# Expert routing cut into eleven parts with expert steps between them, and an earlier residual norm

**Trace summary.** How to read it: one execution, slowest core, us unless ns; L and a number is a source line. 1 busy time by engine, 2 the same in 40 slices (tenths; PEclk the granted TensorE clock), 3 DMA queues, 4 the chain that set the end, 5 groups by cost and what they waited for, 6 DMA issues and landing times. The chain is left out here.

```text
span 2801.5 us, 28688 instructions
## 1 busy us (share of the span) xinstructions
PE 2309.9 (82%) x11556; PEld 1910.3 (68%) x11556; DVE 1663.2 (59%) x2386; ACT 570.1 (20%) x1060; POOL 738.8 (26%) x553
## 2 busy tenths in 40 slices
PE   7999999999678878896998668959996886167778
PEld 6888888888566667795887557948886776023333
DVE  1233321275888875674667677756776778675552
ACT  0422221213222221111023210310342121010101
POOL 1000000011422232302324443103353323434441
PEclk9999999999898899998999879979998998589998
DMA  4421214466877667965999989749999897779996
GB/s 182 157 91 61 91 53 195 173 256 243 327 300 291 260 252 322 378 232 216 386 412 414 392 333 420 302 160 380 409 386 370 337 409 275 292 317 422 381 422 232
DMA packets 95475, 807.75 MB, mean 288 GB/s; under 512 B 10544, under 2 KB 10608, under 8 KB 11760
## 3 DMA queue, kind: packets, MB, share of 16 engines
q0 software_dynamic: 73728, 536.90, 48.3%
q1 hardware_dynamic: 21616, 269.01, 24.5%
HBM read 797.48 MB, written 8.39 MB: 288 GB/s over the span
## 5 line engine op out<-in xcount | busy, mean ns | idle before, releaser
L1938 DVE CUSTOM_DVE_ANT_0 UR<-UR,X 128x2048 f32<-128x2048 f32 x256 | 587.4, 2297 | 307.2 <-DMA UR<-in_peer_u,idx 288.6
L678 POOL DMA_INDIRECT VR<-in_peer_v,idx x256 | 369.6, 1444 | 1150.5 <-DVE VR L1962 928.3
L678 POOL DMA_INDIRECT UR<-in_peer_u,idx x256 | 358.3, 1399 | 879.5 <-DVE gate L1928 567.5
L1962 DVE SCALAR_TENSOR_TENSOR VR<-VR,coef 128x2048 f32<-128x2048 f32 x186 | 437.2, 2350 | 144.4 <-DMA VR<-in_peer_v,idx 141.1
L1155 PE MATMUL acc<-VR,diag 128*128 128x512 f32 x512 | 244.3, 626 | 161.0 <-DMA VR<-in_peer_v,idx 132.6
L1155 PEld LDWEIGHTS acc<-VR,diag 128*128 128x128 f32 x512 | 97.9, 199 | 302.6 <-issue 246.4
L798 PE MATMUL acc<-XT,W 128*128 128x256 f32 x1024 | 264.0, 404 | 0.0
L725 PE MATMUL banks<-XT,W 128*128 128x256 f32 x1152 | 253.5, 382 | 0.6 <-DMA W<-in_sb_chunks 0.6
L733 PE MATMUL banks<-W,MIX 128*128 128x256 f32 x1032 | 233.8, 389 | 23.3 <-DMA W<-in_out_chunks 16.8
L725 PEld LDWEIGHTS banks<-XT,W 128*128 128x128 f32 x1152 | 219.7, 191 | 34.0 <-issue 4.2
L733 PEld LDWEIGHTS banks<-W,MIX 128*128 128x128 f32 x1032 | 200.5, 195 | 56.1 <-issue 27.8
(11 more groups left out here) (346 smaller groups left out, 2802.5 us busy)
## 6 DMA issues: line engine op xcount, KB each, us to landing
W<-in_gdn_chunks SPq DMA_DIRECT2D x28, 2048.0 KB, 8.6
W<-in_sb_chunks SPq DMA_DIRECT2D x28, 2048.0 KB, 11.8
W<-in_out_chunks SPq DMA_DIRECT2D x32, 1536.0 KB, 10.2
W<-in_query_chunks SPq DMA_DIRECT2D x24, 2048.0 KB, 8.6
W<-in_kv_chunks SPq DMA_DIRECT2D x8, 2048.0 KB, 8.1
X<-in_x SPq DMA_DIRECT2D x3, 2048.0 KB, 11.8
R<-in_wide_norms SPq DMA_DIRECT2D x4, 1024.0 KB, 8.7
UR<-in_peer_u,idx POOLq DMA_INDIRECT x256, 11.4
```

The costliest lines, as they stand in the source:

```text
L678: pool.indirect_dma_start(ring[:, n % RING, :], None, rows, bass.IndirectOffsetOnAxis(idx[:, u % 2, t, s:s + 1], 0)).then_inc(landed[n % R ...
L1938: dve.tensor_tensor_reduce(a, a, X[:, TU * UNITS[u][1] + k // SLOTS, :], 1.0, 0.0, ALU.mult, ALU.add, hdot[:, gi, k % GROUP:k % GROUP + 1] ...
L1962: dve.scalar_tensor_tensor(out=a, in0=a, scalar=c, in1=VR[:, m % RING, :], op0=ALU.mult, op1=ALU.add).then_inc(v_freed[m % RING], 1)
```

**Timings so far.**

- time, median of 3 (range): 2800.88 us (2793.78 to 2801.52)
- profiled execution: its own time, its span: 2803.47 us, 2801.5 us
- TensorE busy: 2309.9 us, 82%
- VectorE busy: 1663.2 us, 59%
- GpSimd busy: 738.8 us, 26%
- DMA: 807.75 MB, mean 288 GB/s; 536.90 MB of it gathered rows
- last dense matmul of unit 3 ends: 2361 us
- first routing of unit 3 on VectorE: 2329.02 to 2349.38 us
- second routing of unit 1 on VectorE begins: 1242.06 us
- normalized rows of unit 0's residual on VectorE: 1316.92 us, for 2.98 us
- memory projection of layer 1 on TensorE ends: 1296.6 us

**Computes.**

```python
def peer(x, w_q, sub_keys, u_tab, v_tab):
    ...
    s = jnp.einsum('thpc,pnc->thpn', qry, sub_keys.astype(f32))
    sv, si = lax.top_k(s, PEER_HALF_TOPK)                       # 16 of 128, twice per head
    cand = (sv[:, :, 0, :, None] + sv[:, :, 1, None, :]).reshape(...)
    cv, ci = lax.top_k(cand, PEER_TOPK)                         # 8 of 256 per head, 4 heads
    expert = (i1 * PEER_NKEYS + i2).reshape(T, PEER_HEADS * PEER_TOPK)
    gate = jax.nn.softmax(cv, axis=-1).reshape(T, PEER_HEADS * PEER_TOPK)
    ...
        h = jnp.einsum('td,ted->te', xb, u_tab[eb])
        act = (jax.nn.gelu(h.astype(f32), approximate=False) * gb).astype(x.dtype)
        return jnp.einsum('te,ted->td', act, v_tab[eb])

for i in range(DEPTH):
    ...
    x = layer_norm(DN_ALPHA * x + y, ln_mix_g[i], ln_mix_b[i])
    f = peer(x, peer_w_q[i], peer_keys[i], peer_u[i], peer_v[i])
    x = layer_norm(DN_ALPHA * x + f, ln_ffn_g[i], ln_ffn_b[i])
```

**Modification.** The routing becomes a generator that yields eleven times, the last time when the indices are made; the gates come behind. At every yield VectorE does some expert steps: beside the first tile the steps of unit u-1 from `HELD_FROM` to `BESIDE_FIRST`, beside the second tile the first 16 steps (eight dots) of unit u itself, or steps 16 to 26 for the last unit. `routed` is now signalled when the indices are made, ahead of the gates. Between the two routings of units 1 and 2 stand the remaining steps of unit u-1 and its residual norm; for unit 1 that norm stood behind the second routing. For the last unit, the first eight dots of unit 3 alternate with the last eight value steps of unit 2 between the tiles, and GpSimd gathers these rows in pairs. The plan that spreads the steps over the dense part starts at step 16 instead of 0. The first part that takes indices and replaces maxima is cut into two halves of heads; its instructions stay.

```diff
-    RESIDUAL_WITH_MEMORY, RESIDUAL_BESIDE_QUERIES = 1, 2
+    RESIDUAL_BESIDE_QUERIES = (1, 2)
...
-    ROWS_IN = ({}, {"proj": 26, "mix": 61, "memory": 5, "out": 22, "back": 5},
-               {"proj": 33, "mix": 50, "memory": 6, "out": 24, "back": 6},
-               {"proj": 28, "mix": 47, "memory": 6, "out": 23, "back": 5})
+    ROWS_IN = ({}, {"proj": 20, "mix": 60, "memory": 5, "out": 22, "back": 5},
+               {"proj": 26, "mix": 50, "memory": 6, "out": 24, "back": 6},
+               {"proj": 22, "mix": 47, "memory": 6, "out": 23, "back": 5})
     HELD_FROM = (0, 130, 130, 118)
-    BETWEEN_TILES = (8, 130)
+    BESIDE_FIRST = (0, 144, 144, 128)
+    BEGUN = 2 * GROUP
     ROUTED_AT = 26
...
-        scale = rows_by[HELD_FROM[u]] / sum(ROWS_IN[u].values())
+        scale = (rows_by[HELD_FROM[u]] - rows_by[BEGUN]) / sum(ROWS_IN[u].values())
...
             for u in range(len(UNITS)):
-                for k in range(SLOT_COUNT + GROUP):
+                last = u == len(UNITS) - 1
+                for k in range(GROUP if last else 0, SLOT_COUNT + GROUP):
+                    if k >= SLOT_COUNT and u == len(UNITS) - 2:
+                        if k == SLOT_COUNT:
+                            pool.wait_ge(routed, TU * (u + 1) + 1)
+                        gather(UR, u_rows, u_landed, u + 1, k - SLOT_COUNT)
...
-                if u == RESIDUAL_WITH_MEMORY:
-                    memory_kv(UNITS[u + 1][0], beside=u)
-                    norm(1, u - 1)
                 if u + 1 < len(UNITS):
+                    if UNITS[u + 1][1] == 0:
+                        memory_kv(UNITS[u + 1][0])
                     next_turned(u + 1)
...
             def between_tiles(u):
 
-                if u < 2:
-                    experts.until(max(u - 1, 0), BETWEEN_TILES[u])
-                else:
+                if u in RESIDUAL_BESIDE_QUERIES:
                     experts.rest(u - 1)
-                if u == RESIDUAL_BESIDE_QUERIES:
                     norm_start(1, u - 1)
                     hat(1, u - 1)
-
-            def queries(u, tiles=range(TU)):
+                elif u == len(UNITS) - 1:
+                    for k in range(GROUP):
+                        experts.until(u, 2 * k + 1)
+                        experts.until(u - 1, 2 * (SLOT_COUNT + k + 1))
+                    experts.rest(u - 1)
+
+            def queries(u):
+
+                for t in range(TU):
+                    if t:
+                        between_tiles(u)
+                        unit, lo, hi = u, (BEGUN if u == len(UNITS) - 1 else 0), (ROUTED_AT if u == len(UNITS) - 1 else BEGUN)
+                    else:
+                        unit, lo, hi = u - 1, HELD_FROM[u], BESIDE_FIRST[u]
+                    for i, _ in enumerate(routing(u, t)):
+                        if unit >= 0:
+                            experts.until(unit, lo + (hi - lo) * (i + 1) // PARTS)
+
+            PARTS = 11
...
-                queries(u, range(TU) if u + 1 < len(UNITS) else (0,))
-                if u == RESIDUAL_WITH_MEMORY:
-                    experts.rest(u - 1)
-                    norm_start(1, u - 1)
-                    hat(1, u - 1)
+                queries(u)
             last_unit = len(UNITS) - 1
-            between_tiles(last_unit)
-            experts.until(last_unit, ROUTED_AT)
-            queries(last_unit, (1,))
```

More of the change, by code:

```diff
@@ L272, in build @@
         so_far, step = 0.0, 0
-        scale = rows_by[HELD_FROM[u]] / sum(ROWS_IN[u].values())
+        scale = (rows_by[HELD_FROM[u]] - rows_by[BEGUN]) / sum(ROWS_IN[u].values())
         weights = {a: sum(WEIGHT[n] for n in range(FIRST[u], LAST[u]) if STAGE_OF[n] == a) for a in ROWS_IN[u]}
         for n in range(FIRST[u], LAST[u]):
-            while step < HELD_FROM[u] and rows_by[step + 1] <= so_far * scale:
+            while step < HELD_FROM[u] and rows_by[step + 1] <= rows_by[BEGUN] + so_far * scale:
                 step += 1
@@ L281, in build @@
         STEPS_AT[LAST[u]] = (u - 1, HELD_FROM[u])
-    STEPS_AT[PLAN["kv", 1, 2]] = (RESIDUAL_WITH_MEMORY - 1, STEPS)
     NORM_AT = [2 * (15 + 4 * c) for c in range(4)]
@@ L506, in build @@
             norms += [(0, u, t) for t in range(TU)]
-            if u in (RESIDUAL_WITH_MEMORY, RESIDUAL_BESIDE_QUERIES):
+            if u in RESIDUAL_BESIDE_QUERIES:
                 norms.append((1, u - 1))
@@ L1238, in next_turned, with memory_kv @@
                     read(ins, "xT", u, 0, j)
-            def memory_kv(l, beside=None):
+            def memory_kv(l):
                 for w in range(NKV):
-                    if beside is not None and w == 2:
-                        routing_exp(beside, 1)
                     if w < NKV // 2:
@@ L1545, in _ @@
                     experts.until(u, ROUTED_AT)
-                if u != RESIDUAL_WITH_MEMORY:
-                    routing_exp(u, 1)
+                routing_exp(u, 1)
             norm(1, len(UNITS) - 2)
@@ L1863, in between_tiles, with routing @@
             def between_tiles(u):
-                if u < 2:
-                    experts.until(max(u - 1, 0), BETWEEN_TILES[u])
-                else:
+                if u in RESIDUAL_BESIDE_QUERIES:
                     experts.rest(u - 1)
-                if u == RESIDUAL_BESIDE_QUERIES:
                     norm_start(1, u - 1)
                     hat(1, u - 1)
-            def queries(u, tiles=range(TU)):
-                l = UNITS[u][0]
[L1875 to L1884, removed]
+                elif u == len(UNITS) - 1:
[14 more added lines that the diff above has]
+            PARTS = 11
+            def routing(u, t):
+                l = UNITS[u][0]
+                G8 = range(2 * PH)
+                for i in range(2):
+                    experts_read(dve, "score", u, t, i)
+                for b in G8:
+                    ins = dve.max(tv[:, b, 0:8], s_sb[t][:, b, :])
+                link(ins)
+                yield
+                for half in (G8[:PH], G8[PH:]):
+                    for b in half:
                         dve.max_index(ti[:, b, 0:8], tv[:, b, 0:8], s_sb[t][:, b, :])
@@ L1887, in queries @@
                     link(ins)
[L1888 to L1927, removed]
@@ L1928, in queries @@
-                    link(dve.tensor_tensor(gate[:, u % 2, t, :].rearrange("p (h k) -> p h k", h=PH), cd[t],
-                                           csum[:, 1, :, None].to_broadcast([P, PH, TOPK]), ALU.mult), routed)
+                    yield
+                for b in G8:
+                    ins = dve.max(tv[:, b, 8:16], s_wk[:, b, :])
+                link(ins)
+                yield
+                for b in G8:
+                    ins = dve.max_index(ti[:, b, 8:16], tv[:, b, 8:16], s_wk[:, b, :])
@@ new lines, in routing @@
+                link(ins)
+                yield
+                link(dve.tensor_copy(tif[:, :, :], ti[:, :, :]))
+                tvh = tv[:, :, :].rearrange("p (h s) k -> p h s k", s=2)
+                tih = tif[:, :, :].rearrange("p (h s) k -> p h s k", s=2)
+                c4 = [P, PH, HALF_TOPK, HALF_TOPK]
+                link(dve.tensor_tensor(cand, tvh[:, :, 0, :, None].to_broadcast(c4), tvh[:, :, 1, None, :].to_broadcast(c4), ALU.add))
+                yield
+                flat = sums.rearrange("p (h c) -> p h c", h=PH)
@@ new lines, in routing @@
+                for h in range(PH):
+                    ins = dve.max(cv[:, h, :], flat[:, h, :])
+                link(ins)
+                for h in range(PH):
+                    ins = dve.max_index(ci[:, h, :], cv[:, h, :], flat[:, h, :])
+                link(ins)
+                yield
+                link(dve.tensor_tensor(cd[t], cv[:, :, :], cv[:, :, 0:1].to_broadcast([P, PH, TOPK]), ALU.subtract), cdiff_made)
+                cif = ci[:, :, :].rearrange("p h k -> p (h k)")
+                dve.tensor_scalar(cp[:, 0, :], cif, 4, None, ALU.logical_shift_right)
@@ new lines, in routing @@
+                link(dve.tensor_scalar(cp[:, 1, :], cif, 15, None, ALU.bitwise_and))
+                link(dve.tensor_copy(cpf[:, :, :], cp[:, :, :]))
+                yield
+                h3 = [P, SLOTS, HALF_TOPK]
+                for s in range(2):
+                    o = hot[s].rearrange("p h k i -> p (h k) i")
+                    ins = dve.tensor_tensor(o, cpf[:, s, :, None].to_broadcast(h3), iota16[:, None, :].to_broadcast(h3), ALU.is_equal)
+                link(ins)
+                yield
@@ new lines, in routing @@
+                for s in range(2):
+                    ins = dve.tensor_tensor(hot[s], hot[s], tih[:, :, s, None, :].to_broadcast([P, PH, TOPK, HALF_TOPK]), ALU.mult)
+                link(ins)
+                yield
+                for s in range(2):
+                    ins = dve.tensor_reduce(i12[:, s, :], hot[s].rearrange("p h k i -> p (h k) i"), AX_X, ALU.add)
+                link(ins)
+                link(dve.scalar_tensor_tensor(out=i12[:, 0, :], in0=i12[:, 0, :], scalar=float(NK), in1=i12[:, 1, :],
```

(8 more changed lines are left out.)

**After the run.** Faster: a run takes 3.3% less time than it did.

The changed kernel takes 2707.27 us (median of 4 executions, 2701.75 to 2711.83) against 2801.2 us before: ratio 0.9666, 95% interval 0.9644 to 0.9688.

A forecast was written before the change was run, and what follows sets the result against it. TensorE was taken to bound the dense stages, the gathers the part after the last one. Gains of 22 + 14 + 18 = 54 us from 2801.2 us, with a little perhaps lost to contention, gave 2748 us, range 2720 to 2778.

The forecast's parts named there:

- that moving eight dots ahead of the projection changes nothing: At the projection, where TensorE is already full: moving eight dots ahead of it changes nothing; a little may go to contention.
- The change to unit 2: Unit 1 to 2: earlier residual norm brings normalized rows some 50 us sooner, so TensorE's whole 22 us wait goes.
- The change to unit 3: Unit 2 to 3: routing work fills VectorE's waits for the last value rows, taking 14 of TensorE's 31.64 us wait.
- The tail: After the last dense stage: two gains of 14 us each, less 10 us lost, counted as 18 us net.
- The pairs: Tail: unit 2's value rows and unit 3's dot rows drawn from both rings, 420 for 275 GB/s, give 14 us.
- The broken last routing: Tail: the second routing no longer stops the expert steps, where TensorE stood 18.89 us at 268 GB/s; another 14 us.
- the 10 us charged for a first routing that lasts longer and for rows that start late behind its signal: Tail: first routing lasts until its interleaved steps are done, value rows behind its signal start late; 10 us lost.
- The strongest way to the slower side: Three changes of unit cost 5 us each more than they give; kernel takes 2815 us; chance of slower 0.05.
- ScalarE may not evict the next projection before the longer second routing ends: Every second routing: eight dots inside delay its end by 18 us, and ScalarE may evict the next projection only then.
- the dense stages give the gain back: Memory-bound dense stages return the gained time as longer waits for rows; part of the 2815 us case, slower chance 0.05.

**Why the prediction was wrong.**

The direction was right, the size wasn't: 2748 us with a range of 2720 to 2778 was forecast, 2707 us were measured. The largest single cause of the 94 us is one that the forecast gave nothing: the first eight dots of units 0 to 2 now stand ahead of the next projection, worth 37 us.

**The step that failed: that moving eight dots ahead of the projection changes nothing, since TensorE is full there.** TensorE is full during the projection (30.0 us busy of 30 as unit 3 begins), but the steps that stand late there are still owed in the stages behind it, and there TensorE waits for VectorE: 26.35 us for the first probabilities of unit 3's memory attention before the change, 7.72 us after, and 21.10 us with the dots put back. With only these dots and the plan of their steps put back into the dense part the kernel took 2744.2 us, 37 us more than the changed kernel, and TensorE's gain in the dense parts of units 1 to 3 went from 37.1 us to -6.8. Nor is it the cost of the dots as such: with half of their VectorE work, and then with half of their gathered bytes as well, it took 2747.7 and 2745.2 us (the five executions of the first spread over 24 us, so a few us for VectorE's time can't be excluded). What counts in the main is where they stand. VectorE runs its program in order, and before the change the first dot of a unit stood behind an instruction that waits for TensorE between chunks of the projection (19.36 us of idle time there as unit 3 begins). Nothing of the stream of expert steps could start: no ring buffer came free, so that GpSimd stood 57.22 us between two gathers (14.19 us after the change, 51.75 with the dots put back), and the first V row was asked for only 99.8 us behind the last scores of unit 2 (56.4 after). With the dots in one block right behind the second routing, ahead of that wait, the kernel took 2722.3 us, so the place gives about 22 of the 37 us; the other 15 or so come from their standing between the parts of the routing, where waits for rows are covered by its work. The Trainium skill says, in TensorE: Matmul & The Clock Gate, on the architectural detail of the array, that VectorE's and ScalarE's queues are strictly first in, first out. The trace agrees for VectorE: in the kernel before, three U rows of unit 2 were asked for between 1836 and 1839 us, but their dots ran only behind the instruction that had waited 19.36 us, and then back to back within 7 us (from 1895.13).

**The change to unit 2, forecast 22 us: 20.8 us.** The size held, the reason only in part. The forecast gave it to the earlier norm. With the norm alone put back the kernel took 2715.8 us, 8.5 us more, and TensorE waited 6.69 us: the V steps moved beside the first routing had already made the rows come 30 us sooner (1287.15 in place of 1316.92).

**The change to unit 3, forecast 14 us: 9.0 us.** The mechanism held: with each routing in one piece the wait there was 34.59 us in place of 22.60, and the kernel took 2736.5 us, 29 us more, for this, for the tail and for the eight dots, which stand in a block there too. The term was mis-sized: to give 14 us, routing work had to fill nearly all of VectorE's waits for the last V rows, which were 15.6 us together. But 9.4 us of waits for these rows stayed, one of 5.44 us, and TensorE still waits 22.60 us.

**The tail, forecast 18 us: 35.0 us.** Two terms came as forecast, and the one against them didn't come at all. The pairs were forecast at 14 us: without them the kernel took 2720.8 us, 13.5 more, and on VectorE the sixteen steps up to the start of the last routing took 62.3 us before (2375.48 to 2437.75) and 52.2 after (2299.29 to 2351.45). The broken last routing was forecast at another 14 us: up to its indices it took, with the five dots that go with it, 45.4 us before (2437.75 to 2483.11) and 30.9 after (2351.45 to 2382.35), 14.5 us less, which are the five waits of these dots for rows (14.3 us together before, none after). The term that failed is the 10 us charged for a first routing that lasts longer and for rows that start late behind its signal. That routing with the ten steps that go with it took 46.5 us before (2329.02 to 2375.48) and 43.5 after (2255.78 to 2299.29), and behind it stand two waits for rows, of 5.01 and 1.05 us, which lie within the 52.2 us. So 3 us were gained where 10 were to be lost. Another 6.6 us of the 35.0 are the mark's: the tail is counted from the last scores on TensorE, and VectorE began that routing 29.8 us ahead of them before and 36.4 us after; what moved it isn't known. The Trainium skill, in Perfetto Trace Analysis under Roofline, puts what a single core can pull at its 16 DMA engines, about 435 GB/s; the traces fit: up to 423 GB/s over 40 us in the tail, where both rings are drawn on. With one ring it was 259 to 275.

**The strongest way to the slower side** was that ScalarE may not evict the next projection before the longer second routing ends, and that the dense stages give the gain back. Of the first little shows: TensorE's first wait for the turned input, which ScalarE evicts, went from 2.79 to 4.78 us behind the change to unit 2 and from 2.93 to 3.72 behind the one to unit 3. The second doesn't show: the dense stages gained 37.1 us.

Put back one at a time, the four parts (the dots, the interleaving, the pairs, the norm) cost 37, 29, 13.5 and 8.5 us, together 88 of the 94 us. They overlap: the 15 us of dots in a block are counted in the 37 and in the 29, and the norm's place and the steps beside the routing remove the same wait. So the near match of the sum is no proof that they add. Unit 3's dense part gains more (20.0 us) than unit 2's (4.7); in unit 2 TensorE's wait for the probabilities of the memory attention hardly moved (35.20 us before, 33.43 after), and why it didn't stays open.

**What to carry to other kernels.**

- Look on an in-order engine for the instruction that waits longest, and ask what stands behind it that could already run. The cost of a piece of work there is its place, not its length: halving eight dots gave nothing that shows beyond the spread, moving them gave 37 us.
- An engine that is full in one stage may still be owed work there. A stream of small prefetched pieces that starts late is paid for in later stages, in waits that bear other names. The same matmul looked up in both traces shows where.
- With a shallow ring, put pieces that need rows between pieces that don't, and draw on two rings at the same time.

**What the runs showed that was not expected.**

In the stretches where the gathers go through one ring of three 1 MB buffers they ran at 259 to 275 GB/s, where they go through both mostly at 384 to 423 GB/s (355 in one stretch of 40 us, 2510 to 2550 after), although the same engine issues them all. That fits a rate set by the depth of the ring, but it isn't shown; a deeper ring wasn't tried. And two of the kernels of the experiments spread more than the kernel before: 2793 to 2807 us before, 2702 to 2712 us for the kernel after, but 2726 to 2751 us with each routing in one piece and 2709 to 2732 us with the dots in a block. Why stays open.
